# Hybrid encoder layer on 8 cores: all output factors on GpSimd, attention not waiting for them, together with moved waits and casts, and a shorter rotary step

### Which function is being tuned?

```python
# x: (8, 2048, 1024) float32
proj = rms_norm(x, norm_w) @ w_in
u_a, z_a, q, k, v, z_b, g = split(proj)      # 512, 512, 3*8*64, 8*64, 8*64, 512, 2048
q = rope_partial(rms_norm(q, q_norm_w), pos)  # rotates 16 of 64 head dimensions
k = rope_partial(rms_norm(k, k_norm_w), pos)
# three banded attentions (windows 128, 512, 2048; dilations 1, 4, 16),
# merged by the softmax of their log-sum-exps: one numerator and one denominator
attn = merge(dilated_band_attention(q[:, :, p], k, v, window, dilation) for p in range(3))
y_b = (attn * silu(z_b)) @ w_proj_attn
# bidirectional complex recurrence, 32 groups x 64 states x 16 channels per direction
xs[t] = ab * xs[t - 1] + bb @ u_a[t]          # and the same backwards
y_s = Re(C_f xs_f) + Re(C_b xs_b) + d * u_a
h, gate = split(gelu(y_s) @ w_glu + b_glu)
y_a = (h * sigmoid(gate) * silu(z_a)) @ w_proj_ssm
out = x + (sigmoid(g_a) * y_a + sigmoid(g_b) * y_b) @ w_out
```

### What was edited?

VectorE computes none of the output factors and GpSimd all 16. Only `k_group`, the refill of the second value tile, and the copies and fills that write over the factors' inputs wait for them (semaphore `ga`). The waits for the `szb_d` and `ut_d` stores move from ahead of the first head pair to places in it. The casting DMAs of the second head pair (3 of 5), of `wza`, `wglu` and `wps` and those behind them are issued at other steps of the recurrence. The rotary step multiplies once by cosine and sine into a doubled temporary and adds, in place of two multiplications and an addition in PSUM. Denominators of a query block are computed behind the evacuation of Q and K in ScalarE's order. In the fourth head pair the numerator is copied out of PSUM as in the others, and the next block waits for that copy, not for the finished quotient.

```diff
--- before.py
+++ after.py
@@ -110,7 +110,6 @@
 
 
 GLIST = attention_groups()
-NCA = 6
 NG = 20
 NP = 16
 
@@ -196,7 +195,7 @@
     M.jdent = sb("s_jdent", at + 256, [128, 128], BF16)
     M.identf = sb("s_identf", at + 512, [128, 128], F32)
     M.band = sb("s_band", at + 1024, [128, 1664], BF16)
-    M.rp = [sb("rp%d" % i, at + 4352 + 512 * i, [128, 8, 16], F32) for i in range(2)]
+    M.rp = [sb("rp%d" % i, at + 4352 + 1024 * i, [128, 8, 2, 16], F32) for i in range(2)]
     M.kw = sb("kw", at + 6400, [128, 1], F32)
     M.wcol = sb("wcol", at + 6432, [128, 2], F32)
     M.M8 = sb("M8", at + 7424, [128, 32, 2, 2], F32)
@@ -221,6 +220,7 @@
     M.PT = [sb("PT%d" % i, a, [128, 2, 512], BF16) for i, a in enumerate((PT_, PT_ + 2048, HB_ + 12288, WA_ + 8192))]
     M.rden = sb("rden", RD_, [128, 512], F32)
     M.num = sb("num", HB_ + 14336, [128, 512], F32)
+    M.num3 = sb("num3", at + 4352, [128, 512], F32)
     M.SX = sb("SX", SX_, [128, 32, 2, 258], BF16)
     M.CAre = sb("CAre", CA_, [128, 32, 9, 16], BF16)
     M.NCAim = sb("NCAim", CA_ + 9216, [128, 32, 9, 16], BF16)
@@ -269,7 +269,6 @@
     M.Br = [sb("Br%d" % i, a, [16, 2, 2048], F32) for i, a in enumerate((QK0, VA0))]
     M.BA = sb("BA", HB_, [128, 2, 32, 8, 16], BF16)
     M.BBb = sb("BBb", RD_, [128, 2, 32, 16], BF16)
-    M.SC = [sb("SC%d" % i, P2_ + 4096 + 2304 * i, [128, 4, 9, 16], F32) for i in range(2)]
     M.SCG = [sb("SCG%d" % i, SCAN + 2304 * i, [128, 4, 9, 16], F32) for i in range(2)]
     M.CT = sb("CT", SCAN + 4608, [128, 2, 32, 16], F32)
     M.BBk = sb("BBk", SCAN + 5120, [128, 2, 32, 16], BF16)
@@ -393,6 +392,10 @@
         def v_orders(hp):
 
             va, tok = VN[hp % 2], vtok_d[hp]
+            if hp == 1:
+                Y.wait_ge(S("ga"), 16)
+                for i, n in enumerate((96, 80, 80)):
+                    Y.wait_ge(S("d_szb%d" % i), n)
             for q in range(4):
                 Y.wait_ge(S("v_ev"), 4 * hp + q + 1)
                 for h in range(2):
@@ -587,7 +590,7 @@
         gt(M.BB[:, 1], M.BB[:, 1], tmp2, ALU.add).then_inc(S("bb"), 1)
         G.wait_ge(S("bb"), 2)
         G.tensor_copy(out=M.BBb[:], in_=M.BB[:]).then_inc(S("bbb"), 1)
-        gs(M.NAI[:], M.AI[:, 0:9], -1.0, ALU.mult).then_inc(S("nai"), 1)
+        step(gs(M.NAI[:], M.AI[:, 0:9], -1.0, ALU.mult))
         for lo, hi, j in ((0, 16, 8), (16, 32, 0)):
             G.tensor_copy(out=M.M8[:, lo:hi, 0, 0:1], in_=M.AR[:, j, lo:hi].unsqueeze(2)).then_inc(S("m8"), 1)
             G.tensor_copy(out=M.M8[:, lo:hi, 1, 1:2], in_=M.AR[:, j, lo:hi].unsqueeze(2)).then_inc(S("m8"), 1)
@@ -621,16 +624,15 @@
         G.wait_ge(S("ba"), 16)
 
         G.wait_ge(S("ct"), 8)
-        for n in range(16 - NCA):
-            dst, c1, f1, c2, f2 = output_factors((NCA + n) // 2)[n % 2]
+        for n in range(16):
+            dst, c1, f1, c2, f2 = output_factors(n // 2)[n % 2]
             if n:
                 G.wait_ge(S("ga"), n)
             gt(M.SCG[0][:], c1, f1, ALU.mult).then_inc(S("bam"), 1)
             gt(M.SCG[1][:], c2, f2, ALU.mult).then_inc(S("bam"), 1)
             G.wait_ge(S("bam"), 2 * n + 34)
             gt(dst, M.SCG[0][:], M.SCG[1][:], ALU.subtract).then_inc(S("ga"), 1)
-        G.wait_ge(S("ga"), 16 - NCA)
-        G.wait_ge(S("ca"), NCA)
+        G.wait_ge(S("ga"), 16)
         G.memset(M.PRD[0][:], 0.0).then_inc(S("m16"), 1)
 
         G.wait_ge(S("m8"), 8)
@@ -647,11 +649,8 @@
         gs(M.M16[:, :, 1, 0:1], M.M16[:, :, 1, 0:1], 2.0, ALU.mult).then_inc(S("m16"), 1)
 
 
-        for blk in range(5):
+        for blk in range(3):
             store_WA(2, blk)
-        w_in_cols(wza_d, 512, 512, "c_wa3")
-        rows(wglu_d, "w_glu", "c_late")
-        rows(wps_d, "w_proj_ssm", "c_late")
         G.wait_ge(S("sx0"), 1)
         G.wait_ge(S("sf"), 16)
         G.wait_ge(S("sb"), 16)
@@ -664,14 +663,22 @@
 
         prev = M.zst[:]
         for k in range(128):
-            if k % 8 == 4 and k < 44:
-                store_WA(3, k // 8)
+            if k in (3, 8):
+                store_WA(2, 3 + k // 8)
+            if k == 13:
+                w_in_cols(wza_d, 512, 512, "c_wa3")
+            if k in (19, 24, 29, 34, 39):
+                store_WA(3, (k - 19) // 5)
             if k == 44:
+                rows(wglu_d, "w_glu", "c_late")
+            if k == 50:
+                rows(wps_d, "w_proj_ssm", "c_late")
+            if k == 56:
                 rows(wpa_d, "w_proj_attn", "c_late")
-            if k in (52, 60, 68, 76):
-                i = (k - 52) // 8
+            if k in (62, 68, 74, 80):
+                i = (k - 62) // 6
                 w_in_cols(wg_d[i], (4096, 5120, 4608, 5632)[i], 512, "c_late")
-            if k == 84:
+            if k == 86:
                 rows(wo_d, "w_out", "c_late")
             b, i = divmod(k, 8)
             prd, tot, new = M.PRD[k % 2], M.SUM[k % 2], M.NEWR[:, i]
@@ -861,8 +868,6 @@
         T.wait_ge(S("sf"), 16)
         T.wait_ge(S("sb"), 16)
         T.wait_ge(S("se"), 32)
-        T.wait_ge(S("ca"), NCA)
-        T.wait_ge(S("ga"), 16 - NCA)
         T.wait_ge(S("bbb"), 1)
         T.wait_ge(S("d_band"), 32)
 
@@ -884,11 +889,9 @@
             T.wait_ge(S("mask"), 20 * hp + g + 1)
             if kind == "A":
                 a = 4 * hp + qb
-                if 1 <= a <= 12:
+                if a:
                     T.wait_ge(S("numc"), 2 * a)
                     T.wait_ge(S("rden"), 3 * a - 1)
-                elif a:
-                    T.wait_ge(S("fin"), 12 + 2 * (a - 12))
                 if qb == 0:
                     T.wait_ge(S("d_vin"), 256 * (hp + 1))
                     if hp == 1:
@@ -911,6 +914,7 @@
                 T.wait_ge(S("kall"), u - 1)
             elif u == 0:
                 T.wait_ge(S("bbk"), 1)
+                T.wait_ge(S("ga"), 16)
                 T.wait_ge(S("qkt"), 64)
             rows = slice(64 * (u % 2), 64 * (u % 2) + 64)
             for gl in range(4):
@@ -970,7 +974,8 @@
             elif m == 4:
                 T.wait_ge(S("exp"), 80)
             elif m == 6:
-                T.wait_ge(S("fin"), 20)
+                T.wait_ge(S("numc"), 32)
+                T.wait_ge(S("rden"), 48)
             if kind in ("yf", "yb"):
                 if n % 2:
                     continue
@@ -1117,8 +1122,6 @@
                 A.wait_ge(S("va_one"), 1)
             elif n == 4:
                 A.wait_ge(S("ba"), 16)
-                A.wait_ge(S("ca"), NCA)
-                A.wait_ge(S("ga"), 16 - NCA)
             A.activation(out=VN[hp % 2][:, 0, :, 4 * q:4 * q + 4, :].rearrange("p h j d -> p j h d"),
                          in_=ps[2][:].rearrange("p (j h d) -> p j h d", j=4, h=2), func=AF.Copy).then_inc(S("v_ev"), 1)
 
@@ -1216,15 +1218,12 @@
                 A.activation(out=M.SE[k % 4][:], in_=second, func=AF.Copy)
                 A.activation(out=M.SX[:, 16 * d + n, :, 2:257:2], in_=first, func=AF.Copy).then_inc(S("se"), 1)
         A.preload_act_table_set("natural_log_exp_and_others")
-        for i, n in enumerate((96, 80, 80)):
-            A.wait_ge(S("d_szb%d" % i), n)
-        A.wait_ge(S("d_ut"), 16)
 
         def denominators(a):
             hp, qb = divmod(a, 4)
             A.wait_ge(S("pv"), 16 * hp + 4 * qb + 4)
             if a:
-                A.wait_ge(S("fin"), a if a < 12 else 12 + 2 * (a - 12))
+                A.wait_ge(S("fin"), a)
             else:
                 A.wait_ge(S("bbk"), 1)
             A.activation(out=M.rden[0:64, :], in_=ps[6][64:128, :], func=AF.Ln).then_inc(S("rden"), 1)
@@ -1234,10 +1233,10 @@
 
         for hp in range(4):
             for t in range(NG + 2):
+                if hp < 3 and 3 <= t < 19:
+                    qk_evac(16 * (hp + 1) + t - 3)
                 if t >= 2 and GLIST[t - 2][0] == "F":
                     denominators(4 * hp + GLIST[t - 2][1])
-                if hp < 3 and 3 <= t < 19:
-                    qk_evac(16 * (hp + 1) + t - 3)
                 if t < NG:
                     kind, i = GLIST[t]
                     p = 20 * hp + t
@@ -1248,6 +1247,8 @@
                             A.wait_ge(S("pv"), 16 * hp - 3)
                     elif q >= 3:
                         A.wait_ge(S("pv"), q - 2)
+                    elif q == 2:
+                        A.wait_ge(S("d_ut"), 16)
                     A.activation(out=score_cols(kind, i, probs(hp, t)), in_=score_cols(kind, i, psum[:, 4:6, :]),
                                  func=AF.Exp, scale=0.125).then_inc(S("exp"), 1)
                 if hp == 3 and 2 <= t < 18:
@@ -1340,15 +1341,12 @@
             if n >= 2:
                 V.wait_ge(S("rope"), n - 1)
             for k, (lo, hi) in enumerate(((0, 6), (6, 8))):
-                tt(rp[:, lo:hi, :], q[:, lo:hi, 0:16], M.rope[:, k, i, 1].unsqueeze(1).broadcast_to([128, hi - lo, 16]),
-                   ALU.mult).then_inc(S("rp"), 1)
-            V.wait_ge(S("rp"), 4 * n + 2)
-            for k, (lo, hi) in enumerate(((0, 6), (6, 8))):
```

(51 more changed lines are left out.)

### What did one profiled run look like?

The page is one execution under the profiler, slowest core; times in us unless marked ns, Lnnn a source line. Parts: engine busy times, 40 slices in busy tenths (PEclk is TensorE's granted clock), DMA queues, the critical chain, the costliest instruction groups (busy, mean ns, idle before and its releaser), DMA issues.

```text
span 845.7 us, 18747 instructions; the slowest of 8 cores (828.0 to 845.7 us)
## 1 busy us (share of the span) xinstructions
PE 714.6 (84%) x5785; PEld 402.3 (48%) x5785; DVE 498.9 (59%) x1003; ACT 412.0 (49%) x838; POOL 478.9 (57%) x941
## 2 busy tenths in 40 slices
PE   0566789896798799889978987879998998998986
PEld 0534456443455565555544554637443443443432
DVE  1469879893489669967884643472833343342442
ACT  3579664673468657856773444544521121120220
POOL 2699999961999999999999999300000000000000
PEclk9999999998799799989997998999999999999999
DMA  8849654347961327355563292146800601403204
GB/s 190 220 139 165 80 69 113 119 73 95 135 93 15 76 33 107 59 112 81 91 142 124 85 197 93 51 137 190 297 1 0 186 14 50 151 1 98 102 1 149
DMA packets 108665, 87.47 MB, mean 103 GB/s; under 512 B 78336, under 2 KB 93016, under 8 KB 106712
## 3 DMA queue, kind: packets, MB, share of 16 engines
q1 hardware_dynamic: 80088, 65.27, 28.3%
q0 software_dynamic: 25504, 16.52, 15.8%
q10 hardware_dynamic: 2976, 4.49, 1.6%
HBM read 83.66 MB, written 33.54 MB: 139 GB/s over the span
## 4 chain that ended last, share of the span: by engine, by line
PE 63%; DVE 10%; ACT 9%; DMA 8%; issue 7%; SPq 3%; DVEq 0%; ACTq 0%
PE ps L308 63%; DMA szb_d<-szb 3%; SPq L352 2%; ACT PT L1251 2%; DVE xnb L1324 2%; DVE qbf L1318 1%; DMA zal<-za_d 1%; DVE HB L1318 1%; DMA xin<-x 1%; DMA szr<-szb_d 1%; DMA za_d<-zas 1%; ACT rden L1231 1%; ACT rden L1230 1%; DVE ps L1318 1%; DVE nst L1331 1%
## 5 line engine op out<-in xcount | busy, mean ns | idle before, releaser
L308 PE MATMUL ps<-WA,xnT 128*128 128x128 bf16 (+1 forms) x1024 | 162.1, 314 | 22.9 <-DVE qbf L1318 20.1
L308 PEld LDWEIGHTS ps<-WA,xnT 128*128 128x128 bf16 x1024 | 79.6, 102 | 95.5 <-issue 49.8
L308 PE MATMUL ps<-xnT,wg 128*128 128x512 bf16 x512 | 115.7, 379 | 0.1
L1311 ACT ACTIVATE sga<-ps,bias 128x512 f32<-128x512 f32 x32 | 22.0, 688 | 137.3 <-PE ps L308 137.1
L1318 DVE TENSOR_TENSOR PT<-PT,s_band 128x1024 bf16<-128x1024 bf16 (+2 forms) x64 | 56.3, 880 | 45.1 <-ACT PT L1251 44.8
L1251 ACT ACTIVATE PT<-ps 128x1024 bf16<-128x1024 f32 (+2 forms) x64 | 61.4, 959 | 40.6 <-PE ps L308 39.9
L308 PEld LDWEIGHTS ps<-xnT,wg 128*128 128x128 bf16 x512 | 50.0, 98 | 60.7 <-issue 0.5
L308 PE MATMUL ps<-QKT 64*128 64x128 bf16 (+3 forms) x624 | 49.7, 286 | 23.0 <-ACT PT L1251 9.1
L502 POOL TENSOR_TENSOR SX<-SUE,PRE 128x64 bf16<-128x64 f32 x127 | 68.8, 542 | 0.0
L308 PE MATMUL ps<-wo,mixT 128*128 128x512 bf16 x256 | 57.6, 387 | 10.7 <-DVE mixT L1318 10.7
L502 POOL TENSOR_TENSOR PRE<-M,NEWR 128x128 f32<-128x128 f32 x127 | 63.3, 498 | 0.0
(11 more groups left out here) (193 smaller groups left out, 1502.7 us busy)
## 6 DMA issues: line engine op xcount, KB each, us to landing
xin<-x SPq DMA_DIRECT2D x16, 512.0 KB, 8.0
xres<-x SPq DMA_DIRECT2D x16, 512.0 KB, 4.0
out<-xres SPq DMA_DIRECT2D x16, 512.0 KB, 4.8
VA<-vtok SPq DMA_DIRECT2D x64, 64.0 KB, 3.2
wg_d<-w_in POOLq DMA_DIRECT2D x4, 1024.0 KB, 8.6
za_d<-zas ACTq DMA_DIRECT2D x16, 256.0 KB, 2.1
zal<-za_d SPq DMA_DIRECT2D x16, 256.0 KB, 3.3
wg<-wg_d SPq DMA_DIRECT2D x4, 1024.0 KB, 12.6
```

The lines of the kernel that those rows point to most:

```text
L308: return T.matmul(out, lhsT, rhs, start=start, stop=stop, skip_group_check=True)
L1311: A.activation(out=M.sga[n % 2][:], in_=pt[:], func=AF.Sigmoid, bias=M.bgate[:, k:k + 1]).then_inc(S(kind), 1)
```

### What were the times without the change?

| what | value |
|---|---|
| median of 3 runs | 845.38 us (844.28 to 846.43) |
| profiled execution: its own time; span of its slowest core | 846.82 us; 845.7 us |
| spans of the 8 cores | 828.0 to 845.7 us |
| busy TensorE / VectorE / ScalarE / GpSimd | 714.6 / 498.9 / 412.0 / 478.9 us |
| chain that ended last | PE 63%, DVE 10%, ACT 9%, DMA 8%, issue 7%, SPq 3% |

### What was expected?

The prediction took TensorE as the bound, with gaps left by other engines. Its terms, 6.6 + 5 + 5 + 5 + 3 - 2, gave about 22.5 us off 845.4, so 823 us, range 811 to 835 us.

### Did it help?

Change in run time: -1.0%.

| | before | after |
|---|---|---|
| median, 6 runs each | 845.27 us (844.28 to 847.05) | 836.13 us (834.08 to 840.38) |
| ratio after / before, 95% interval | | 0.9895 (0.987 to 0.9921) |
| profiled execution: its time; span of its slowest core | 846.82; 845.7 us | 840.38; 839.2 us |
| busy TensorE / VectorE / ScalarE / GpSimd | 714.6 / 498.9 / 412.0 / 478.9 us | 704.3 / 479.0 / 411.1 / 503.0 us |

The change takes 9.1 us off, and 22.5 us were forecast. In some executions the cores of one half of the chip are granted a lower clock and the time is some per cent longer; the ratios leave these out, while the medians told with the experiments hold them. The profiled execution of after was the slowest of its six, so stages are compared by their starts, each the mean over the eight cores of one profiled execution.

The account below looks back on a forecast made before the run.

Parts of the forecast that it names:

- the rotary step: Rotary step, mostly early stage where VectorE sets the pace: about 0.3 us saved per 64 tiles, 5 us on the path.
- the fourth pair: Fourth head pair of attention: the earlier release was to be worth 3 us.
- the order of Q and K: Between a block's denominators and next exponential: evacuation of Q and K leaves, about 0.6 us per 12 blocks, 5 us of 7.
- The start of the attention: TensorE's gaps before the first exponential: 6.6 us for one gap plus 5 us for the stage ending sooner.
- 6.60 us whole: TensorE's gap before the first exponential: removed whole, 6.60 us, as no exponential waits for a store any more.
- 5 us for the earlier end of the stage: Before attention: VectorE rid of six factors, no casting DMA beside last szb stores; 5 us, most of the 5.26 us gap included.
- The end of the recurrence: GpSimd's recurrence: starts near 209 us and ends near 537 us, as before near 535 us.
- The charge of 2 us: Last stage's second block, needing the whole recurrence, comes forward to about 543 us; 2 us charged for that closeness.
- The rival of the forecast: Attention, 314 us: TensorE without gaps granted a tenth less clock, about 28 us net, ending at 851 us; chance of slower 0.05.

### Why the prediction missed: the start came, the rest was given back

The forecast was 823 us (811 to 835), 22.5 us less than before; the kernel took 836.13 us, 9.1 us less (ratio 0.9895, 0.987 to 0.9921). The direction was right and the size was not. Counted by stage on the mean of the cores, the start brought 11.7 us, three pairs of attention 2.4, and the fourth took 4.6 back. Two steps of the forecast failed: the rotary step was taken for a gain of 5 us and is a loss, and the fourth pair was to be 3 us shorter and is 4.6 us longer. A third, the order of Q and K, was too large.

**The main cause.** The kernel is faster because no casting DMA is in flight any more beside the stores of `szb` (the silu of z_b) ahead of the attention. Before, GpSimd finished its factors at 179 us and issued weight casts from 181.5 us on; a store of `szb` then took up to 14.7 us to land on the profiled core, and the first exponential came at 211.6 us (mean of eight cores). With the change GpSimd computes factors until 196.6 us, the stores land in about 2 us and the first exponential comes at 199.8 us. With only the casts moved in the kernel before, all its waits kept, that exponential came at 200.7 us and the kernel took 837.39 us (ratio 0.992). With all waits put back into the changed kernel it took 835.18 us (ratio 0.9894), the same as without them. With six factors back on VectorE and the casts still held, the first exponential came at 200.3 us. So the moved casts are enough for 10.9 of the 11.7 us, and the changed kernel does not need the moved waits. What these waits would have brought with the casts left in their old place was not run.

**The start of the attention: 11.6 us forecast, 11.7 measured.** The forecast counted TensorE's gaps (6.60 us whole, 5 us for the earlier end of the stage) and not ScalarE's wait of 13.81 us, since projections filled part of it; that was the right count. Its reason was half wrong: it named the removed waits for the large gap and gave the casts a part of the 5 us. That the sum came out is in part luck, as two smaller effects cancel. The 28 us that VectorE no longer spends on factors brought little: with the casts moved alone the first evacuation into `UT` (the turned inputs of the recurrence) came at 151.3 us and the first exponential at 200.7; with VectorE rid of the factors too and the old rotary step they came at 149.9 and 197.9 us. The new rotary step took most of that back, to 150.9 and 199.8 us. These are means of single executions whose cores lie 4 to 7 us apart, so these two effects are likely and not shown.

**The rotary step: 5 us forecast, a loss measured.** The step that failed is the price of the addition. I took the saved multiplication for a gain of 0.3 us a tile and left the addition at its 0.30 us, although its two operands now lay in SBUF. In the first projection it took 853 ns on average and 2.94 us at most on the profiled core, so the three operations (346, 211 and 853 ns) cost 1.41 us where five had cost 1.18 us; the last normalisation came 2.0 us later. Beside GpSimd's recurrence it took 476 ns (551 on the mean of the cores). With the old step put back the addition was at 300 ns in all 16 tiles, that normalisation came at 116.8 us and not 119.1, the first exponential at 197.9 and not 199.8, and the recurrence took 332.6 us and not 338.7; the kernel took 832.22 us (ratio 0.9864, 0.9803 to 0.9925).

That fits the Trainium skill, "SBUF — State Buffer", section "Who interferes with whom": a VectorE instruction with two SBUF inputs contends with a GpSimd instruction that reads SBUF, and one with at most one SBUF input does not, outside the two-port modes. The trace agrees on both sides: 299 to 300 ns in every tile with an operand in PSUM, 300 to 2945 ns without.

**Q and K ahead of the denominators: 5 us forecast, 2.4 measured for the three pairs together.** The first three pairs shrank from 231.7 to 229.4 us, with the rotary step and more casts in them. With the casts moved alone they took 233.9 us, and with all of the change but the rotary step 230.5, so up to 3.4 us may be the order's; these are single profiled executions, whose cores lie 4 to 12 us apart. The step took the work taken out of one chain for time won. On the profiled core TensorE's wait for Q and K fell from 9.4 to 0.3 us, but its waits for the exponentials rose from 3.6 to 10.7 us and for normalised tiles from 6.8 to 10.5 us: another wait of the same engine stood right behind. And the casts that the change moves into these pairs were put at nothing there. The order was not tried alone.

**The fourth pair: 3 us less forecast, 4.6 us more measured.** Here a step was missing: the forecast let the attention start earlier and gave the casts no place in the fourth pair. They are tied to steps of the recurrence, and the cast of w_out, 24.7 us from issue to landing, now fell inside the pair; the stores of `Kall` took up to 10.3 us and VectorE waited 9.5 us for them. The pair's length follows that cast. It took 83.0 to 83.2 us in three programs that issue it 2.6 to 5.9 us into the pair, 79.4 and 79.8 us in two that issue it 2.8 and 6.8 us ahead (the second without the earlier release of the next block), and 76.4 us with the late casts issued closer together, 31.8 us ahead, when it landed about 7 us before the pair. The last is 2.0 us less than before, which is what the earlier release can have brought. The rotary step has a hand in this too: with the old one put back and no cast moved, the recurrence ran faster, the cast came 8.4 us sooner, and the pair took 79.4 us and not 83.0.

**The end of the recurrence: about 537 us forecast, 540.2 measured, and 2 us charged.** It had ended at 528.9 us on the mean of the cores; the 535 us of the forecast were one core's. It runs 15.1 us longer than before, though it starts 3.8 us earlier. With the casts moved alone it took 329.2 us (323.6 before, 338.7 with the change), so about 5.6 us are the casts in it; about 6.1 us go with the rotary step put back. The rest stays open. It is the next bound: when the fourth pair was made 6.6 us shorter, TensorE waited up to 11.8 us for it and the kernel took 845.20 us (ratio 0.9996). With the change as it is one core of eight waited for it, 3.5 us. The charge of 2 us misses how such a wait is paid: on a core that waits the stretch behind it took 47.5 us and on the others 38.3 to 40.0.

**The rival of the forecast**, a lower granted clock in an attention without gaps, did not show where the gaps went: in the first pair the clock was 0.89 to 0.96 before and 0.93 to 1.00 after. It fell in the fourth pair, from 0.89 to 0.96 before to 0.88 to 0.92, where TensorE has more gaps than before: on the profiled core it was 0.66 in the 10 us in which TensorE worked 5.91. The clock alone did not make the pair longer: with the late casts moved it was 0.86 to 0.96 there (mean 0.90, as with the change), and the pair was 6.6 us shorter. Where the clock does cost time is behind the attention, after a wait and not in a stretch without gaps. In the kernel with the shorter pair TensorE stood still for 11.8 us on one core, and its granted clock was then 0.50, the lower level of 1.2 GHz, for about 30 us of work. All nine cores of three profiled executions on which TensorE waited 1.9 us or more for the recurrence needed 47.0 to 48.3 us from block 2 to the mixing; a core that waited 1.0 us needed 38.3. One core of another program took 48.1 us without such a wait, after 5 us in which TensorE worked 2.80.

What stays open: how much of the time the rotary step alone costs, since the intervals overlap; what the order of the denominators is worth alone; and why the last eight steps of the recurrence take 2.5 to 5.6 us longer (17.6 us before, 21.0 after, 20.1 with the old rotary step, 23.2 with the shorter pair). The gating products of the last stage, two SBUF operands each, mostly ran behind the recurrence before (on the mean of the cores 0.6 of the four began ahead of its end) and run beside it now (3.9 of four; on the profiled cores median 1594 ns, 1226 before); with the casts moved alone 2.1 of the four began ahead of its end, and the last eight steps took 18.3 us. No run took them away.

### What carries over to other kernels?

Ask of a moved stage what stays tied to another clock: here the casts follow GpSimd's steps, so an attention that comes 14 us earlier runs into a cast that had mostly landed ahead of it before. When a wait vanishes, look for what DMA made it long before crediting whoever removed the wait; one run with the waits back and one with the casts moved alone tell most of it. Count where the operands lie before counting instructions: a step with two fewer operations was the slower one, because its addition read SBUF twice beside a busy GpSimd. And price a new wait of TensorE with the clock behind it: a wait of 1.9 to 11.8 us for the recurrence cost about 9 us more in the work after it.

### What did the runs show of the hardware?

An addition on VectorE of two SBUF operands, 300 ns alone, took up to 2.94 us, longer than any single GpSimd instruction that ran beside it (0.83, 1.15 and 1.13 us): it was held over several of them. GpSimd suffers as well: the recurrence took 338.7 us with that addition and 332.6 us without (336.1 and 339.8 in two other programs with it).

Closely spaced issues cost GpSimd more than their own 0.84 us: with two casts four steps apart in place of six, eight steps took 24.8 us and not 22.5. On six of eight cores GpSimd stood still for 1.9 to 6.1 us ahead of one issue, each time until 0.4 us after the cast before it had landed.

After TensorE had stood still for 11.8 us, its granted clock was 0.50 for about 30 us of nearly full work and then 1.00. Over all eight programs the stretch from the second block to the mixing took 47.0 to 48.3 us on the nine cores that had waited 1.9 us or more for the recurrence, and 38.3 to 40.3 us on the others but one (48.1).
